# One runtime loop in place of 27 unrolled steps in a hybrid-mixer and expert kernel

### What is the reference?

```python
h = concatenate([meta, x])                                   # 4112 tokens
proj = rmsnorm(h, mix_norm) @ w_in                           # width 3080
y_lru = rmsnorm(rglru(conv(xb), r, i) * gelu(gb))            # 512 wide
y_dn  = rmsnorm(gated_deltanet(silu(conv(q, k, v)), beta, g)) * silu(z)   # 4 heads of 128
h = h + concatenate([y_lru, y_dn]) @ w_out
u = rmsnorm(h, ffn_norm)
group = top1(softmax(u @ group_w + group_b)); experts = top2 inside the group
h = h + sum over the 2 experts of gate * (silu(u @ w_gate[e]) * (u @ w_up[e])) @ w_down[e]
out = rmsnorm(h, final_norm)[16:]
```

### What does the change do?

The middle of the mixer stage becomes a runtime loop. steps(eng, body) keeps i = -2 to 3 and 31 to 35 unrolled, and runs i = 4 to 30 in a Fori of each engine, whose body is traced once with i as a register value. In it Step takes the branch for a value that is not an int: every letter is on, nX is i plus a constant, and waits compare with computed registers. Around this:

- ACT loads "natural_log_exp_and_others" at the head of every body, not at i = -2 alone.
- A settle() stands behind certain waits, ahead of instructions of SP, DVE and POOL.
- In the expert stage, PE's body begins with a value_load of the block's expert number and a wait for w_ready.

```diff
+LOOP = (4, TILES - 2)
 def steps(eng, body):
-    for i in range(-2, TILES + 3):
+    for i in range(-2, LOOP[0]):
+        body(Step(i))
+    with eng.Fori(LOOP[0], LOOP[1]) as i:
+        body(Step(i))
+    for i in range(LOOP[1], TILES + 3):
         body(Step(i))
 ...
@@ sync: raw_chunks and body
                                 need(sp, sem("w_sq"), s.squares + KT * n + c - 1)
+                                settle(sp)
                         need(sp, sem("x_turned"), s.pF)
+                        settle(sp)
                         need(sp, sem("h_ready"), s.nR)
+                        settle(sp)
                         need(sp, sem("u2_ready"), s.nR)
+                        settle(sp)
                         need(sp, sem("u_stored"), 16 * s.nR)
+                        settle(sp)
                             need(sp, sem("w_sq"), s.squares + KT)
+                            settle(sp)
@@ scalar: body
-                    if s.i == -2:
-                        nc.scalar.preload_act_table_set("natural_log_exp_and_others")
+                    nc.scalar.preload_act_table_set("natural_log_exp_and_others")
@@ vector: level_x, and body ahead of copy_predicated, max and max_index
                     if l < 7:
+                        settle(dve)
                         a = nc.vector.copy_predicated(second_half(X, l), mask_of(l), second_half(bB, l))
...
                         need(dve, sem("X_ident"), s.nG)
+                        settle(dve)
...
+                        settle(dve)
                         link(s, nc.vector.max(m8[:], rg8[:]), 2)
+                        settle(dve)
                         link(s, nc.vector.max_index(i8[:], m8[:], rg8[:]), 3)
...
+                        settle(dve)
                         link(s, nc.vector.max(v8[:], el8[:]), 8)
...
+                        settle(dve)
                         link(s, nc.vector.max_index(j8[:], v8[:], el8[:]), 9)
@@ gpsimd: body
                         need(pool, sem("vn_full"), s.pG)
+                        settle(pool)
...
                         need(pool, sem("gates_ready"), s.nS)
+                        settle(pool)
...
                         need(pool, sem("yt_ready"), s.nO)
+                        settle(pool)
@@ tensor, expert stage: body
                     if isinstance(b, int) and b == 0:
                         turn_x(0, 0)
+                    e1 = pe.value_load(blk[0:1, bass.ds(3 * b, 1)], min_val=1, max_val=NE)
+                    pe.wait_ge(sem("w_ready"), e1)
                     pe.wait_ge(sem("x_high"), b + 1)
```

### What does the profiler show before the change?

How to read it: one execution, slowest core, us unless ns; L and a number is a source line. 1 busy time by engine, 2 the same in 40 slices (tenths; PEclk the granted TensorE clock), 3 DMA queues, 4 the chain that set the end, 5 groups by cost and what they waited for, 6 DMA issues and landing times. The chain is left out here.

```text
span 3484.7 us, 84629 instructions
## 1 busy us (share of the span) xinstructions
PE 3190.0 (92%) x30288; PEld 2439.3 (70%) x30289; DVE 2588.9 (74%) x6942; ACT 2026.5 (58%) x4399; POOL 953.0 (27%) x986
## 2 busy tenths in 40 slices
PE   2888999999999999999999999999489999999970
PEld 2777878888888888888888888887244555555430
DVE  5778678777777777777777777777478888888754
ACT  4555555555555555555555555554367767777656
POOL 2313212121212122212221222122035444444430
PEclk9899999999999999999999999999789999999995
DMA  6010121111111111121111111111458777777749
GB/s 241 31 50 13 38 68 56 66 58 68 56 63 61 68 56 62 58 70 58 62 56 64 60 65 59 62 56 56 181 157 266 228 218 203 193 207 216 238 86 391
DMA packets 117965, 380.46 MB, mean 109 GB/s; under 512 B 18705, under 2 KB 18834, under 8 KB 105362
## 3 DMA queue, kind: packets, MB, share of 16 engines
q1 hardware_dynamic: 81586, 269.70, 21.4%
q0 software_dynamic: 29216, 89.30, 11.1%
q10 hardware_dynamic: 6848, 17.12, 1.2%
HBM read 280.05 MB, written 96.01 MB: 108 GB/s over the span
## 5 line engine op out<-in xcount | busy, mean ns | idle before, releaser
L590 PE MATMUL pj<-uT,W 128*128 128x128 f16 x15840 | 979.6, 220 | 0.0
L590 PEld LDWEIGHTS pj<-uT,W 128*128 128x128 f16 x15840 | 936.6, 98 | 43.9 <-issue 38.2
L1902 DVE SCALAR_TENSOR_TENSOR W<-W,ecol 128x512 f16<-128x512 f16 x664 | 447.4, 745 | 112.7 <-ACT W L1847 112.7
L1847 ACT ACTIVATE W<-W,ecol 128x512 f16 x664 | 415.9, 709 | 97.6 <-issue 71.5
L1811 PE MATMUL bA<-W,uT 128*128 128x512 f16 x1992 | 447.2, 381 | 5.6 <-issue 4.3
L1811 PEld LDWEIGHTS bA<-W,uT 128*128 128x128 f16 x1992 | 192.9, 98 | 229.7 <-issue 11.8
L1795 PE MATMUL pj<-W,qs 128*128 x664 | 303.1, 600 | 2.3 <-issue 1.3
L1519 POOL TENSOR_TENSOR dec<-tri,g 128x512 f32<-128x512 f32 x33 | 34.3, 1039 | 988.8 <-DVE g L1277 988.8
L665 PE MATMUL bA<-dec,Mt 128*128 128x128 f32 x1584 | 223.7, 285 | 10.2 <-DVE dec L1250 8.6
L904 ACT ACTIVATE qh<-bA 128x256 f32<-128x256 f32 x198 | 76.8, 388 | 264.7 <-PE bA L665 264.6
L676 PE MATMUL bB<-X,qh 128*128 128x128 f32 x1584 | 222.1, 284 | 4.4 <-ACT qh L904 4.4
(11 more groups left out here) (427 smaller groups left out, 6403.9 us busy)
## 6 DMA issues: line engine op xcount, KB each, us to landing
ht<-w_gate SPq DMA_DIRECT2D x128, 256.0 KB, 3.4
ht<-w_up SPq DMA_DIRECT2D x128, 256.0 KB, 3.2
W<-w_gate SPq DMA_DIRECT2D x32, 1024.0 KB, 5.0
W<-w_up SPq DMA_DIRECT2D x32, 1024.0 KB, 7.6
W<-w_down SPq DMA_DIRECT2D x32, 1024.0 KB, 12.2
x_in<-xm SPq DMA_DIRECT2D x33, 512.0 KB, 4.5
ht<-xm SPq DMA_DIRECT2D x32, 512.0 KB
h_rows<-ht SPq DMA_DIRECT2D x32, 512.0 KB
```

The source lines that it names most:

```text
L590: mm = pe.matmul(pj[g % 2][:, j, :], w16[:, k, w_half(w_high, COL[GROUPS[g]], 512, j * P, P)], (ul if low_u else uh)[:, k, :], start=(k == ...
L1847: nc.scalar.activation(part_of(wx[par][:, 0], k), raw[:, k], ACT.Copy, scale=ecol[par][:, k:k + 1]).then_inc(sem("wx_high"), 1)
L1902: a = nc.vector.scalar_tensor_tensor(out=part_of(wx[par][:, 1], k), in0=raw[:, k], scalar=ecol[par][:, k:k + 1], in1=part_of(wx[par][:, 0] ...
```

### How long did it take before?

| | |
|---|---|
| median of 3 runs | 3486.26 us (3485.86 to 3486.64) |
| profiled execution | 3486.26 us, its span 3484.7 us |
| PE | 3190.0 us busy (92%), 30288 instructions |
| PE weight loads | 2439.3 us (70%) |
| DVE | 2588.9 us (74%), 6942 instructions |
| ACT | 2026.5 us (58%), 4399 instructions |
| POOL | 953.0 us (27%) |
| DMA | 380.46 MB, 109 GB/s over the span |
| mean granted TensorE clock | 0.966 of full speed |

### What was expected?

PE was taken as the bound, with a nearly slack-free chain through ACT and DVE beside it. Terms of 23 + 41 + 8 + 18 = 90 us on 3486.26 gave 3576 us, range 3515 to 3645.

### Faster or slower?

The kernel now needs 1.6% more time.

The changed kernel takes 3542.41 us (median of 6 runs, 3535.80 to 3545.55); the kernel before, run beside it, 3486.45 us (6 runs, 3484.21 to 3490.77). The ratio is 1.0156, 95% interval 1.0144 to 1.0170: slower by 56 us, and inside the range. The forecast of 3576 us was 34 us too high.

What follows compares the result with a forecast made beforehand.

Steps and rivals of the forecast that it cites:

- Register work: Looped steps: computed waits slow 24 handovers from PE's x transposes to vt; 1.5 us a step, 41 us in all.
- Table load: ACT's extra load in every step makes kh late and PE stand 0.75 us at L731; 23 us in all.
- step 3: Branch back of the loop: hidden on PE and DVE, 0.3 us a step on ACT; 8 us in all.
- The expert stage: PE's value_load and wait between L1821 and L1811 cost 0.45 us a pair of blocks; 18 us in all.
- A: Rival: code is fetched at each branch back of the loop, 27 to 68 us more, 3603 to 3644 us; chance 0.26.
- B: Rival: the table load and little else, register work in the looped steps costing nothing, 3535 us; chance 0.15.
- C: Rival: nothing measurable, the table load is dropped and all the rest hides, 3480 to 3493 us; chance 0.05.
- D: Rival: faster, L590's LDWEIGHTS pauses come from streamed code and up to 38 us come back, 3450 to 3479 us; chance 0.02.

Runs made afterwards that it cites:

- E1: Kernel before, with the load of natural_log_exp_and_others at the head of every body: 3513.25 us, ratio 1.0052, step 70.70 us.
- E6: Changed kernel with PE's branch back marked, no table load per step and no read of the expert's number on PE: 3503.61 us, ratio 1.0037.
- E5: Changed kernel with PE's branch back marked as one whose target is to be read ahead: 3540.96 us, ratio 1.0150, step 71.06 us.
- E4: Changed kernel without the table load in each step, which stays at i = -2 alone: 3551.43 us, ratio 1.0166, step 71.59 us.
- E3: Changed kernel with the loop on every engine but PE, whose steps run unrolled: 3537.76 us, ratio 1.0133, step 71.05 us.
- E2: Changed kernel with the loop on PE alone, the other engines' steps unrolled: 3545.81 us, ratio 1.0158, step 71.39 us.
- E7: Kernel before, with only the read of the expert's number on PE and its wait added: 3502.87 us, ratio 1.0041, pair 20.35 us.
- E10: E5 with PE's read for block b+1 moved up into block b, ahead of the wait for hm_ready: 3517.70 us, ratio 1.0088, pair 19.64 us.
- E11: Changed kernel run again, unaltered: 3546.85 us, ratio 1.0163, step 71.44 us.
- E12: Kernel of E5 (changed kernel, PE's branch marked) run again: 3534.17 us, ratio 1.0133, step 71.05 us.
- E9: Kernel before, with ten PE-only loops of 150 to 1300 equal matmuls behind its end: taken branches 207 to 218 ns up to 700; total not read.
- E8: Changed kernel without the table load per step, three steps written out in each round of the loop: 3540.36 us, ratio 1.0145, mean step 71.2 us.

### Why was the prediction right and wrong?

**The verdict and the range held, the sum didn't.** 3542 lies in 3515 to 3645 and the sign was given 0.93, but the likeliest figure was 34 us too high. The excess is in the looped step: 72.6 predicted, 71.49 measured, 27 x 1.1 = 30 us. Register work priced too high, PE's branch priced too low and a false rule of adding lie behind it. That the 20 us for looped loads that cost nothing and the 20 us missing for the branch come out even is luck.

**1. Table load: mechanism right, size nearly.** It wasn't dropped (37 rows of 1283 ns at the head of the body, 36 more than before), made kh late, and reached PE at vt: 0.65 us alone (E1), 0.60 as the step from E6 to E5, against 0.75. No pause stood behind a load: in E1 that of L1058, a switch of set, runs from 1508.91 for 1.28 us and ACT's next operation starts at 1510.21. By the drain of some 1380 ns at each switch of set that the Trainium skill names ("ScalarE: Activation LUTs", What ACT_TABLE_LOAD costs) it would have been an estimated 2.1 us a step; the trace does not agree. But in the changed kernel the load cost nothing (E4), for a reason of step 3: PE was later still. The mark that I had named, PE idle at L731 with vt as releaser, is absent from its profile and there in E1, E3 and E5.

**2. Register work: mis-sized.** Predicted 1.5 us a step, at 24 handovers of 0.06; measured 0.40 with the branches included (E6), that is 11 us in place of 41. The 0.09 us between two operations of the expert loop was a true row but no price for each link of the chain: I read it as most of the sums running while their engine waited or was still working. This term alone is 30 of the 34 us, the others' errors having cancelled.

**3. The branch: it failed for PE.** "Hidden" by PE's queue was the step that failed. The branch took 3600 ns on PE, its queue covered 2.5, and PE stood 1.1 us (E2). I had priced it at the 222 ns of a short loop. With the branch unmarked the step is 1.04 us longer than E6's 70.45, so 28 us where I had 8. For ACT and DVE the branch is 45 and 56 ns, and the 0.3 us I gave ACT is within the 0.40 of step 2.

**4. The expert stage: total right, parts not.** 0.45 us a pair by 39 pairs was 18 us, measured 19.3 (and 14.6 alone, E7). The pair grew by 0.72, and the 83 blocks less 7 unrolled are 38 pairs, not 39, so 27 us; PE's waits for gathered rows fell from 12.6 to 6.6 us over 820 us of looped blocks in return, and the remaining 2 us I didn't trace. The wrong block, too. The gap opened at the branch, where I had thought 0.65 us of cover enough for the read and most of the branch. By that slip L1842 of the other block now starts late after its own DVE result (L1950 ends at 2931.00, L1842 starts at 2931.93), so its cover is 0.93 us, not the 0.2 of before, and it holds the read. I had taken the cover of before for a fixed thing. E10 shows that the read costs nothing once it stands elsewhere.

**The adding.** I summed chain and PE. They are two paths: through ACT and DVE, 1.00 us (E3; 1.01 in E5), and PE's own, 1.34 to 1.44. The step takes the longer one. From start to start, E5 loses 0.22 us at the gates (L710), 0.58 at vt (L743) and 0.19 at dec (L677). The changed kernel loses 1.27 at the branch, nothing at the gates and at vt, and again 0.19 at dec. So PE's pause covers 0.80 us of the chain, the table load's whole share in it, and only the last 0.19 comes on top.

**The rivals.** *A* had the mechanism: the body is fetched at each branch back, on PE, q8 showing it. 3.6 us on the sequencer is more than the 2 to 3 I took, and the 1.1 us left uncovered lie in its 1 to 2.5. What was wrong is that they come on top of the chain: they lie beside it and add 0.4 us a step, 12.7 us by E11 and E12, not 27 to 68. Its sign, an engine standing over 1.5 us, was just missed with 1.1 to 1.4. The Trainium skill ("Runtime: NRT & Kernel Launch", Instruction fetch mechanics) has the rule that a taken branch out of the current two-page window waits for a fetch. With the wait the trace agrees: in E9 the branches take 0.2 us in the loop of 700, where q8 is silent, and over 4 in that of 900, where it brings some 9 packets a round. With a window of two such pages it does not, if a page is one of q8's packets of 16 KB: a step's 6.4 packets bring some 1640 instructions of PE, an estimated 510 in two, and a body of 700 matmuls with 700 weight loads still branched in 208 ns. The wait begins between 700 and 800 matmuls in a body on PE, and by E5 the 811 of the step are held with the hint. *B* came nearest by its total (3535), with register work at nothing; but that is luck: its table load was covered, and PE's branch, which it left out, took its place. *C* and *D* fell. *D*'s pauses of LDWEIGHTS don't come from streamed code: in E5, whose loop q8 leaves alone, they are as long as before, 38.6 us beside 38.2, and PE doesn't feel them.

```profile
L602 PEld LDWEIGHTS pj<-uT,W 128*128 128x128 f16 x15840 | 937.5, 98 | 44.3 <-issue 38.6
```

### What carries over to other kernels?

A loop around long code is not free of code loading: look first at COMPARE_BRANCH of each engine's sequencer, at the pause behind it and at the instruction queues, and compare the body's length with one that branches cheaply; a hint on the back edge took 3600 ns to 216. Costs on a path beside the one that decides must not be added to it: write down the paths, add within each, and take the longest, then ask which would be next. A register read costs by its place: put it where the sequencer is ahead, not between a result that is awaited, a branch and the matmuls that need PE at once.

No version beat the kernel before. The nearest is E6 with 1.0037; with the read moved up as in E10 and no load per step the full change should come to the same, which wasn't run.

### What did the runs show that I had not expected?

- PE's taken branch costs 207 to 218 ns up to 700 matmuls in the body, and 3.3 to 4.8 us at 800 to 1300 (but for the first at 800), not growing with length (E9, one execution). On ACT and DVE, with 96 and 165 instructions of work a step, it is 45 and 56 ns; with three times as many, both stood 2.8 and 3.1 us on average behind it (E8).
- With the hint q8 fell from 283 packets to 49 and had one in all of the loop (530 to 2376 us): the rounds loaded next to nothing by it (E5), which is more than an earlier fetch.
- The same read (TENSOR_LOAD 303 ns, FUSED_REGOPS 151, SEQ_ASSERT 18 in the changed kernel) was worth 0.7 us a pair behind the branch and nothing where it ran some 4 us ahead of the transposes (E7, E10).
- Removing 1.28 us of work from an engine's chain in each looped step changed nothing while PE's pause at its branch lay over it, and was worth 0.6 us a step once that was gone (E4, E6).
